# A transformer backbone kernel: modulation units whole in the first half of attention, context rows turned one projection tile earlier

## The diff under test

In the first sixteen steps of attention a whole unit is multiplied instead of a half, and in the last sixteen none; VectorE reads a row out after each fourth step of the first sixteen instead of after each eighth. The context rows are transposed ahead of the fourth latent tile (`t == TT - 1`) instead of behind it; ScalarE's order of copies follows. The wait for the scaled context columns stays ahead of the fifth tile.

```diff
--- before.py
+++ after.py
@@ -691,8 +691,9 @@
 
             pe.wait_ge(wlat_in, 16)
             for t in range(TT + TC):
+                if t == TT - 1:
+                    rows_turned(1)
                 if t == TT:
-                    rows_turned(1)
                     pe.wait_ge(t_out, 3 * KC)
                 if t >= 2:
                     pe.wait_ge(lat_out, t - 1)
@@ -793,7 +794,9 @@
                 for j in range(KEYS // P):
                     ins = nc.tensor.transpose(pp[3][:, j * P:(j + 1) * P], pe_[:, n % 2, j * P:(j + 1) * P], ident[:, :])
                 ins.then_inc(pt_ps, 1)
-                ada_half(MID + n // 2, n % 2)
+                if n < ALL_UNITS - MID:
+                    ada_half(MID + n, 0)
+                    ada_half(MID + n, 1)
                 pe.wait_ge(pt_out, n + 1)
                 if n >= 1:
                     pe.wait_ge(o_out, n)
@@ -1023,7 +1026,7 @@
                     nc.scalar.activation(cqs[:, t, QL + KVL - w:], bank(2 + t % 2)[:, 0:w], ACT.Copy).then_inc(lat_out, 1)
 
             stats(1)
-            latents(0, TT)
+            latents(0, TT - 1)
             turned(1)
             act.wait_ge(ada_col, 3)
             act.wait_ge(t_out, 2 * KC)
@@ -1031,7 +1034,7 @@
                 nc.scalar.activation(aT[:, k, 0:NCTX], aT[:, k, 0:NCTX], ACT.Identity,
                                      scale=acol[:, 1, 1, k:k + 1], bias=acol[:, 0, 1, k:k + 1]).then_inc(t_out, 1)
 
-            latents(TT, TT + TC)
+            latents(TT - 1, TT + TC)
             act.wait_ge(lat_out, TT + TC)
             cyf = cy.rearrange("p c n -> p (c n)")
             for t in range(TT + TC):
@@ -1367,8 +1370,8 @@
                 link(V.reciprocal(stat[:, n % 4, 2:3], stat[:, n % 4, 1:2]))
                 dve.wait_ge(pv_ps, n + 1)
                 V.tensor_scalar(oo[:, t, hd * VH:(hd + 1) * VH], bank(4)[:, 0:VH], stat[:, n % 4, 2:3], None, ALU.mult).then_inc(o_out, 1)
-                if n % 8 == 7:
-                    ada_row_of(2 + n // 8)
+                if n % 4 == 3 and n < ALL_UNITS - MID:
+                    ada_row_of(2 + n // 4)
             for _ in conv:
                 pass
```

## What the kernel has to compute

```python
for i in range(DEPTH):                      # two layers
    m = silu(c) @ ada_w[i] + ada_b[i]       # ada_w[i] is (1024, 6 * 1024)
    sh1, sc1, g1, sh2, sc2, g2 = split(m, 6)
    a = modulate(rmsnorm(h, norm_mix_w[i]), sh1, sc1)
    if i == 0:                              # 512 latent rows, 256 context rows
        ac = modulate(rmsnorm(ctx, norm_mix_w[i]), csh1, csc1)
        y = even_mixer(a, ac, ...)          # conv group, and attention: 8 heads, 768 keys
    else:
        y = short_conv_mixer(a, ...)
    h = h + g1 * y
    f = modulate(rmsnorm(h, norm_ffn_w[i]), sh2, sc2)
    h = h + g2 * moe_ffn(f, ...)            # 64 experts, 6 for each token
# even_mixer: latents = a @ w_in[:, 1024:]; per head softmax(q k^T) v;
# the context rows give keys and values only
```

## The kernel as it stood

| | |
|---|---|
| time, median of 3 runs | 2167.19 us (2166.77 to 2168.15) |
| profiled execution | 2165.58 us, span 2163.0 us |
| granted TensorE clock, mean | 0.942 |
| TensorE busy | 1922.2 us (89%) |
| VectorE busy | 1636.2 us (76%) |
| ScalarE busy | 1298.2 us (60%) |
| the chain that ended last | TensorE 84%, VectorE 10%, ScalarE 2%, DMA 2% |
| the chain, 165 to 333 us (attention) | nearly all TensorE |
| load of one modulation unit in attention, issue to landing | 7.3 us, median of 14 |

### One profiled run, no edit

One profiled execution on the slowest core, in us unless ns is written; L12 is line 12 of the kernel. 1 busy time (PEld: TensorE's weight loads), 2 busy tenths in 40 slices (PEclk: granted clock), 3 DMA queues, 4 the chain that ended last, 5 costly groups with the idle time before them and its releaser, 6 DMA issues.

```text
span 2163.0 us, 31791 instructions
## 1 busy us (share of the span) xinstructions
PE 1922.2 (89%) x8954; PEld 1472.6 (68%) x8954; DVE 1636.2 (76%) x2171; ACT 1298.2 (60%) x1931; POOL 501.4 (23%) x610
## 2 busy tenths in 40 slices
PE   5899998888999999999980899888999999999960
PEld 3535554466888888888860687366888888888850
DVE  1275664467999999999978433475999999999968
ACT  2213433216888888988861311124988888888951
POOL 2000001021333333333323000021333333333313
PEclk9999999989999999999995899989999999999985
DMA  9244553337999999999979230136999999999955
GB/s 340 77 175 156 196 195 127 113 106 256 374 379 391 385 371 375 371 377 361 383 261 325 60 104 14 34 128 207 370 368 371 387 400 396 378 381 384 366 195 211
DMA packets 185952, 586.51 MB, mean 271 GB/s; under 512 B 41165, under 2 KB 75005, under 8 KB 160688
## 3 DMA queue, kind: packets, MB, share of 16 engines
q1 hardware_dynamic: 145664, 529.52, 65.8%
q0 software_dynamic: 40240, 56.36, 7.2%
HBM read 597.18 MB, written 74.53 MB: 311 GB/s over the span
## 4 chain that ended last, share of the span: by engine, by line
PE 84%; DVE 10%; ACT 2%; DMA 2%; issue 1%; SPq 0%; DVEq 0%; ACTq 0%; POOLq 0%
PE pp L645 20%; PE pp L647 19%; PE pp L646 19%; PE pp L942 5%; PE pp L827 5%; DVE acc L1601 4%; PE pp L720 3%; PE pp L801 2%; PE pp L657 2%; PE pp L773 2%; PE pp L886 1%; DMA adax<-in_ada_w 1%; PE pp L704 1%; PE pp L794 1%; PE pp L926 1%
## 5 line engine op out<-in xcount | busy, mean ns | idle before, releaser
L1432 DVE TENSOR_TENSOR wl<-adaw,wh 128x1024 fp32r<-128x1024 f32 x520 | 613.5, 1220 | 47.4 <-ACT wh L1117 46.8
L1117 ACT ACTIVATE wh<-adaw 128x1024 fp32r<-128x1024 f32 x532 | 541.1, 1086 | 19.8 <-PE pp L647 19.5
L645 PE MATMUL pp<-wh,xTh 128*128 128x512 f32 x1040 | 420.3, 404 | 11.9 <-DVE xTl L1554 11.9
L646 PE MATMUL pp<-wl,xTh 128*128 128x512 f32 x1040 | 409.4, 394 | 0.0
L647 PE MATMUL pp<-wh,xTl 128*128 128x512 f32 x1040 | 408.2, 393 | 0.0
L1432 DVE TENSOR_TENSOR wl<-raw,wh 128x1024 fp32r<-128x1024 f32 x260 | 307.0, 1222 | 39.0 <-ACT wh L1117 38.8
L609 POOL DMA_INDIRECT rows_of_experts<-yo,yid x130 | 133.7, 1028 | 718.5 <-ACT yo L1169 707.4
L1117 ACT ACTIVATE wh<-raw 128x1024 fp32r<-128x1024 f32 x260 | 263.7, 1082 | 0.0
L645 PE MATMUL pp<-wh,hTh 128*128 128x512 f32 x552 | 229.3, 415 | 13.5 <-DVE hTl L1445 10.0
L645 PEld LDWEIGHTS pp<-wh,xTh 128*128 128x128 f32 x1040 | 198.5, 191 | 50.2 <-DVE xTl L1554 6.2
L647 PEld LDWEIGHTS pp<-wh,xTl 128*128 128x128 f32 x1040 | 197.3, 190 | 42.4
(11 more groups left out here) (293 smaller groups left out, 2663.0 us busy)
## 6 DMA issues: line engine op xcount, KB each, us to landing
adaw<-in_exp_w_gate SPq DMA_DIRECT2D x195, 512.0 KB, 5.4
adaw<-in_exp_w_up SPq DMA_DIRECT2D x195, 512.0 KB, 6.9
adaw<-in_exp_w_down SPq DMA_DIRECT2D x65, 1024.0 KB, 7.3
raw<-in_exp_w_down SPq DMA_DIRECT2D x65, 1024.0 KB, 7.5
adaw<-in_ada_w SPq DMA_DIRECT2D x22, 2048.0 KB, 7.4
raw<-in_exp_w_gate SPq DMA_DIRECT2D x65, 512.0 KB, 4.8
raw<-in_exp_w_up SPq DMA_DIRECT2D x65, 512.0 KB, 6.6
yl<-rows_of_experts SPq DMA_DIRECT2D x16, 1536.0 KB, 9.7
```

Source lines behind the costliest of these rows:

```text
L645: mmul(o, lh, rh, start=start, stop=False)
L646: mmul(o, lh, rl, start=False, stop=False)
L1117: nc.scalar.activation(wh[:, u, cols], raw(r)[:, cols], ACT.Copy).then_inc(s["whd" if u == 2 else "whg"], 1)
L1432: ins = V.tensor_tensor(wl[:, u, cols], raw(r)[:, cols], wh[:, u, cols].bitcast(f32), ALU.subtract)
```

## On the chip

Run time stayed within half a per cent, up by 0.26%.

The kernel after takes 2171.88 us (median of 12 runs, 2170.22 to 2182.34) against 2167.03 us before (12 runs on the same chips, 2165.09 to 2169.96): a ratio of 1.0026, 95% interval 1.0015 to 1.0036, so 4.9 us slower by the medians. The change is small and clear of the noise.

What follows compares the result with a forecast made beforehand. The prediction took TensorE to bound the kernel in attention. Its terms summed as 2167.2 + 13.7 - 4.6 - 1.9 - 0.7 = 2173.7 us; it forecast 2173.5 us, range 2169 to 2178.5.

Steps and rivals of the forecast that it cites:

- The second half adds 0.86 us in each of sixteen steps: Attention's first sixteen steps: the second half unit of modulation adds 0.86 us each, 13.7 us in all.
- Its rival: Attention's last sixteen steps: PV starts up to 0.85 us sooner, about 2161 us; within 0.2% 0.24, faster 0.04.
- A load lands 7.3 us after issue and has 8.8, so no stall, with little room: Modulation unit loads in attention: landing 7.3 us after issue, buffer wanted again after about 8.8 us, no stall expected.
- The fourth projection tile fills TensorE's wait, 4.6 us, and keeps the granted clock up, 1.9 us: Projections: the fourth tile fills TensorE's 4.61 us wait for context columns, -4.6 us, and runs at full clock, -1.9 us.
- The row moves off the chain, 0.7 us: End of attention: VectorE's 0.68 us modulation row, ahead of the last taps, moves to the middle, -0.7 us.

## Review

### Why the prediction was right, and where its terms were off

The prediction gave 2173.5 us, range 2169 to 2178.5, and slower by over 0.2% as the likeliest outcome. The kernel took 2171.88 us against 2167.03 before. Direction and mechanism were right. Two small gains were missing from the sum (0.5 us in the last sixteen steps, 1.1 us at the end of attention), one gain was a little large (0.7 us for VectorE's modulation row, which no longer ends attention, 0.5 measured), and 0.7 us are unexplained.

The main cause, outright: in each step of attention PV (the exponentials times V, on TensorE) cannot start before ScalarE's copy of `pT` (128x768, 0.81 us) is done. With nothing else to do TensorE idles 0.90 us for it, and half a unit of modulation (four of the matmuls that make the modulation rows, 1.0 us) fits into that wait, the step's slot, almost exactly. The change puts two halves into sixteen slots and none into the other sixteen. TensorE does no more work than before, but 16 x 0.86 = 13.8 us of it now stand outside the slots and about as much idle time, 16 x 0.90 us, appears in the slots left empty. With the units moved alone the kernel took 2179.7 us, 12.6 more than before; with the units spread over every second step instead of the first sixteen it took 2171.62 us, the same as the change; with each empty slot filled again by half a unit's worth of unused matmuls, 1.0 us each, attention took 0.48 us longer in all, not 16 (the whole kernel 2174.51 us). These runs leave no room for the two other causes, loads that come too fast and the sum of TensorE's work. The second edit, the context rows transposed one tile earlier, hides most of the loss: alone it took 2160.19 us, 7.0 less than before.

In the profiled executions, one of each kernel, by starts in the two chains of waits:

| stretch | before, us | after, us | difference | predicted |
|---|---|---|---|---|
| to the start of the second projection | 76.25 | 69.81 | -6.44 | -6.5 |
| to the first attention step's transposes | 92.95 | 92.95 | 0.0 | 0 |
| from there to the last PV | 163.17 | 176.62 | +13.45 | +13.7 |
| last PV to the matmuls of the convolution's mean | 6.34 | 5.81 | -0.53 | -0.7 |
| the mean's matmuls | 6.36 | 5.28 | -1.08 | 0 |
| from there to the output projection's second half | 16.66 | 16.65 | 0.0 | 0 |
| to the end of the span | 1801.27 | 1800.58 | -0.69 | 0 |
| span | 2163.0 | 2167.7 | +4.7 | +6.5 |

Point by point:

- **"The second half adds 0.86 us in each of sixteen steps": right.** The chain has 1.85 us where it had 0.99 to 1.00. Its rival, that PV had waited for the modulation matmuls and the last sixteen steps would win 0.85 us each, fell: an ordinary step went from 4.48 to 4.45 us. The prediction left that gain out as under 0.1 us each; it is 0.03 us, about 0.5 in all. What decided this ahead of the run was one comparison: the copy ended at 209.24 us and PV's weights went in at 209.32.
- **"A load lands 7.3 us after issue and has 8.8, so no stall, with little room": right.** Issued closer together, the loads landed after 7.2 to 8.3 us, 7.7 by the median, and TensorE waits for none of them in the profiled execution. In that of the kernel with the units alone one took 8.8 us, and TensorE's weight load waited 0.37 us for it. With the loads spaced out again (units in every second step) the kernel's median is 0.3 us lower only, but its ten runs lie within 2.8 us where the twelve of the change lie within 12.1. Late loads could make that difference in spread; no profile of one of the longer runs is there to show it. All that the record has of the longest, 2182.34 us, is its mean granted clock, 0.938 where the others had 0.942 to 0.944.
- **"The fourth projection tile fills TensorE's wait, 4.6 us, and keeps the granted clock up, 1.9 us": right, 6.44 us together; that it comes so close to the 6.5 is in part luck.** The idle stretch of 4.61 us is gone, the granted clock in 66 to 70 us is 1.00 (2.4 GHz) where it stood at 0.50 (1.2 GHz) just behind the idle stretch, and the whole gain is still there at the first attention step. But the first three tiles ahead of it, the same instructions throughout, took 17.2 to 18.6 us in the profiled executions of the four kernels with the turned rows (17.43 in the kernel after). By that alone the gain could have come out at 5.3 us, as it did at this place with the turned rows alone (5.44 us). In the Trainium skill, "TensorE: Matmul & The Clock Gate", section "What's actually happening", it is said that "the default state is throttled, and activity releases the throttle". The trace agrees at this place: the low level stood behind idle time and is gone with it.
- **"The row moves off the chain, 0.7 us": right in kind, 0.5 us measured.** The 0.68 us row is gone, but VectorE goes on 1.95 us after the start of the last PV (339.38 and 341.33 us) where it went on after 1.80 (332.37 and 334.17), because the last PV and the read of its output take 0.15 us longer on the chain.
- **Missed: the clock at the end of attention, 1.1 us, the largest of the missing terms.** The prediction had the clock right at one idle stretch and did not ask about the other, TensorE's wait for VectorE's last taps. The mean's eight instructions behind it take 6.36 us before and 5.28 after, though they are the same work: the granted clock is at 0.50 for 5 us of them before and for 3 us after. That is read from the traces; why the clock changed earlier is not shown (the last section has what speaks for the empty slots).
- **Not explained: 0.7 us in the two expert stages and what lies between them**, where the code is the same. In the four experiments' profiled executions this stretch takes from 1799.9 to 1801.4 us, so it is no more than executions differ by.

### What to carry to other kernels

Work that runs on the bounding engine can be free where it stands, because it fills a wait that another engine sets in each step. Before such filler is moved or bunched, compare in the timeline when the step's true releaser ends with when the next dependent instruction starts. If the two meet, as the copy's end at 209.24 and PV's weight load at 209.32 us did here, a slot hides as much work as it is long and no more, and the filler has to be dealt out evenly, one slot's worth a step. In this kernel the second edit alone, without the first, is the version to keep: 2160.19 us.

### What the runs showed of the hardware

In the one profiled execution of each kernel, the granted clock fell sooner behind the last PV where the slots ahead of it stood empty, and the work behind the wait was faster. TensorE ends attention and waits 4 to 5 us for VectorE's taps. The table by stretch of the kernel before (length, busy us, and behind them the granted clock) there:

```profile
333.80:336.80 3.00, 0.05 (x1) 0.00 (x0) 2.77 (x5) 0.00 (x0) 1.52 (x4) 1.00 0.97 341
336.80:337.80 1.00, 0.00 (x0) 0.00 (x0) 0.96 (x2) 0.00 (x0) 0.46 (x1) 0.73 1.03 426
337.80:343.70 5.90, 4.99 (x6) 2.17 (x7) 0.82 (x2) 0.00 (x0) 2.37 (x5) 0.50 0.42 156
```

In the kernel before the last PV is over at 333.9 us, the clock falls within 336.8 to 337.8 us, and the mean's matmuls, from 338.71 us on, spend 5 us at 0.50. In the kernel after the last PV is over at 341.0 us, and the clock falls within 340.9 to 341.9 (0.83 in that stretch, 0.50 from 341.9 to 348.2). The mean's matmuls start at 345.19, so it is back after their first 3 us (0.96 from 348.2 to 350.5). So more of the low stretch lies over VectorE's taps, where it costs nothing. With each empty slot filled again by half a unit's worth of unused matmuls, and the row still off the chain, the last PV is over at 340.41 us, and the clock falls late again, although the idle stretch is as short as in the kernel after:

```profile
341.40:342.40 1.00, 0.00 (x0) 0.00 (x0) 0.93 (x3) 0.00 (x0) 0.00 (x0) 1.00 0.00 0
342.40:343.40 1.00, 0.00 (x0) 0.00 (x0) 0.96 (x2) 0.00 (x0) 0.00 (x0) 0.95 0.00 0
343.40:349.60 6.20, 4.95 (x6) 2.19 (x7) 1.16 (x2) 0.00 (x0) 0.00 (x0) 0.50 0.00 0
```

Its mean takes 6.40 us; with the turned rows alone (slots filled, row on the chain) it takes 6.53, with the units alone 5.14 and with the units in every second step 5.33. In six profiled executions, one of each kernel, the three with empty slots ahead of the wait have 5.1 to 5.3 us, and the clock falls within 1 us of the last PV's end; the three with filled ones have 6.4 to 6.5, and it falls about 3 to 4 us behind. No run isolates the clock by itself; that the empty slots bring the fall forward is argued from these six and not shown. A rival stands: the moment at which the clock changes may vary from one execution to the next whatever the slots hold. It does so in the first three projection tiles, where the clock from 44 to 48 us was 0.76 to 1.00 in the kernels with the turned rows, and the same instructions took 17.2 to 18.6 us, a spread as large as the 1.1 us here. More profiled executions of one kernel would decide it.
